# Two decoder blocks on one core: the end of the down matmuls by token halves, padded heads made earlier, the rotary sum on VectorE

### What does this kernel compute?

```python
def rms_norm(x, g):
    xf = x.astype(jnp.float32)
    y = xf * lax.rsqrt(jnp.mean(xf * xf, axis=-1, keepdims=True) + EPS)
    return (y * g.astype(jnp.float32)).astype(x.dtype)
...
def swiglu_2(h, w_gate_up, w_down):
    gu = h @ w_gate_up
    return (jax.nn.silu(gu[..., :D_FF_2]) * gu[..., D_FF_2:]) @ w_down
...
    out = jnp.concatenate([x1 * c - x2 * s, x2 * c + x1 * s, xf[..., ROT_DIM:]], axis=-1)
```

### What does the change do?

In the down stages of FFN 0, 2 and 3, the last five pieces (before: the last two) are taken for the first token half, then for the second; the transposes of the first half's norm are issued ahead of the last four parts. ScalarE makes a square root of a constant into a new tile (`warm`) ahead of the tail, and the weight roundings around the norm are put elsewhere in its order. The projection behind FFN 2 (`kv_v`) takes all eight input tiles for one token half, then for the other. The padded memory heads (`mkz`, `mvz`), the mask's copies and all the zero fills move into the end of FFN 2's up part, in front of `hid_lo(f, 10)`. The rotation drops its matmul with the identity, and VectorE adds the cosine part when it reads the bank. The last output tiles are shared between ScalarE and VectorE.

```diff
@@ -247,6 +247,7 @@
         ones_at = place("ones_at", [P, 76], F32, CB + 7.3125)
         ostat = place("ostat", [P, 3, 12], F32, CB + 7.625)
         minus_half = place("minus_half", [P, 2], F32, CB + 7.78125)
+        warm = place("warm", [P, 4], F32, CB + 7.84375)
         iX = place("iX", [P, GS, P], F32, HB)
         iY = place("iY", [P, GS, P], F32, HB + 6)
         iQ = place("iQ", [P, GS, P], F32, HB + 12)
@@ -262,8 +263,8 @@
 
         kz = place("kz", [P, 2, 2, S], F32, HB + 8)
         vz = place("vz", [P, 2, 2, 2, P], F32, HB + 12)
-        mkz = place("mkz", [P, 4, S], F32, HB + 16)
-        mvz = place("mvz", [P, 2, 4, P], F32, HB + 30)
+        mkz = place("mkz", [P, 4, S], F32, WB + 28)
+        mvz = place("mvz", [P, 2, 4, P], F32, WB + 64)
         q2 = place("q2", [P, 6, S], F32, WB + 8)
         mq1 = place("mq1", [P, 2, S], F32, WB + 14)
         rtmp = [place("rtmp", [P, 2, S], F32, WB + 44 + 2 * i) for i in range(2)]
@@ -272,8 +273,8 @@
         cs = place("cs", [P, 2, S], F32, WB + 54)
         pos = place("pos", [P, S], I32, WB + 42)
         ang = [place("ang", [P, S], F32, WB + 48 + i) for i in range(4)]
-        band_r = place("band_r", [P, 2, S], F32R, WB + 48)
-        ident_r = place("ident_r", [P, P], F32R, WB + 50)
+        band_r = place("band_r", [P, 2, S], F32R, WB + 38)
+        ident_r = place("ident_r", [P, P], F32R, WB + 40)
 
         bank = [ctx.enter_context(nc.psum_tensor(f"bank{i}", [P, 2, S], F32)) for i in range(8)]
         NB = 4
@@ -300,7 +301,7 @@
                   "g_sq", "g_ms", "g_rs", "z_tanh", "seg_raw", "half_set", "g_n", "y_t", "y_hi", "y_lo", "mg_part", "merged", "mg_t", "m_hi", "m_lo", "at_score",
                   "at_max", "at_row", "at_exp", "at_den", "at_p", "at_hi", "sink_up", "band_up", "at_rec", "rope_cs", "zeroed", "mem_heads", "s_step", "gl_sq", "gl_sum",
                   "gl_root", "gl_rs", "picks", "pick_zero", "g_step", "gseg", "ex_done", "ex_free", "gexp", "gdecay", "lev_e", "lev_p", "lev_q", "lev_x", "go_sq",
-                  "go_sum", "go_root", "go_rs", "go_hi", "rope_tab", "rope_sin", "rope_t", "gain_diag", "out_made",
+                  "go_sum", "go_root", "go_rs", "go_hi", "rope_tab", "rope_sin", "rope_t", "gain_diag", "out_made", "out_rest",
                   "out_done"):
             sem(s)
         W = sems
@@ -408,7 +409,9 @@
                     sp.wait_ge(piece_done, q - RAW + 1)
                 sp.dma_start(raw[:, q % RAW, :], w_in[c][:, 1024 * h:1024 * h + 1024]).then_inc(raw_landed[q % RAW], 16)
             for q in range(4):
-                sp.wait_ge(W["out_made"], 8 + 2 * q + 2)
+                sp.wait_ge(W["out_made"], 8 + 2 * q + 2 if q < 2 else 8)
+                if q >= 2:
+                    sp.wait_ge(W["out_rest"], 2 * q - 2)
                 sp.dma_start(out[:, 2 * q:2 * q + 2, :], out_t[:, 2 * q:2 * q + 2, :]).then_inc(W["out_done"], 16)
             sp.wait_ge(W["out_done"], 64)
 
@@ -531,7 +534,8 @@
                         if between and (p, h, s) == (0, 0, 0):
                             between()
 
-            def acc_stage(name, ready, first=None, halfway=None, at=None, lead=0, between=None):
+            def acc_stage(name, ready, first=None, halfway=None, at=None, lead=0, between=None, tail=2):
+
 
                 n = 2 * NUM[name]
 
@@ -551,7 +555,7 @@
                         part(q, 0, d)
                 if lead:
                     ready(n - 1)
-                for q in range(n - 2):
+                for q in range(n - tail):
                     if at and q == at[0]:
                         at[1]()
                     if q >= lead:
@@ -566,11 +570,17 @@
                 pe.wait_ge(split_done, P0[name] + n)
                 ready(n - 1)
                 for d in range(2):
-                    part(n - 2, 0, d)
-                    part(n - 1, 0, d).then_inc(acc_part, 1)
+                    for q in range(n - tail, n):
+                        m = part(q, 0, d)
+                    m.then_inc(acc_part, 1)
+                for q in range(n - tail, n - 2):
+                    part(q, 1, 0)
+                    part(q, 1, 1).then_inc(piece_done, 1)
+                if halfway and tail > 2:
+                    halfway()
                 part(n - 2, 1, 0)
                 part(n - 1, 1, 0).then_inc(acc_part, 1)
-                if halfway:
+                if halfway and tail == 2:
                     halfway()
                 part(n - 2, 1, 1).then_inc(piece_done, 1)
                 part(n - 1, 1, 1).then_inc(piece_done, 1)
@@ -675,7 +685,7 @@
                 if before_down:
                     before_down()
                 acc_stage(f"ffn{f}_down", lambda q: pe.wait_ge(W["ffn_lo"], 11 * f + q // 2 + 1),
-                          lambda: hid_turn(f, 10), halfway)
+                          lambda: hid_turn(f, 10), halfway, tail=2 if f == 1 else 5)
 
             def attention(stage, q_of, k_of, v_of, probs, pt):
 
@@ -730,9 +740,9 @@
                         m = nc.tensor.transpose(quads(bank[4 + 2 * s + d])[:, k, :], xf[:, 4 * d + k, s * P:s * P + P], ident[:])
                     m.then_inc(x_turned, 1)
 
-            ffn(0, x_to_tokens, lambda s, kt: pe.wait_ge(n_lo, 2 * kt + 2), lambda: pe.wait_ge(x_in_done, 4))
-
-            turn("mix", 0, xn)
+            ffn(0, x_to_tokens, lambda s, kt: pe.wait_ge(n_lo, 2 * kt + 2), lambda: pe.wait_ge(x_in_done, 4),
+                lambda: turn("mix", 0, xn))
+
             pair_stage("gate_a", u_hi, u_lo, split_ready("mix"), lambda: turn("mix", 1, xn))
             row_stage("short_cv", u_hi, u_lo)
             row_stage("short_b", u_hi, u_lo)
@@ -1042,13 +1052,21 @@
             first_pair("wo0", u_hi, u_lo, range(6), lambda s, kt: pe.wait_ge(unit_free, on + 2 * s + kt // 3 + 1))
             pe.wait_ge(unit_free, U0["att2"])
             proj_stage("wo0", u_hi, u_lo, None, lambda: turn("ffn2", 0), pairs=(1,))
-            ffn(2, lambda s: turn("ffn2", 1) if s == 0 else None, split_ready("ffn2"))
-
-            turn("kv", 0, xn)
-            def kv_ready(s):
-                pe.wait_ge(n_lo, 16 * SPL["kv"] + 8 * s + 8)
-            nat_piece("kv_v", 0, 0, bank[G0["kv_v"] % 4], h_hi, h_lo, lambda: turn("kv", 1, xn), kv_ready)
-            nat_piece("kv_v", 0, 1, bank[G0["kv_v"] % 4], h_hi, h_lo)
+            ffn(2, lambda s: turn("ffn2", 1) if s == 0 else None, split_ready("ffn2"), None, lambda: turn("kv", 0, xn))
+
+            b = bank[G0["kv_v"] % 4]
+            pe.wait_ge(split_done, P0["kv_v"] + 2)
+            for s in range(2):
+                if s:
+                    turn("kv", 1, xn)
+                for kt in range(KT):
+                    q, c, a = P0["kv_v"] + kt // 4, slice(kt % 4 * S, kt % 4 * S + S), slice(s * P, s * P + P)
+                    pe.wait_ge(n_lo, 16 * SPL["kv"] + 8 * s + kt + 1)
+                    mm(b[:, s, :], h_hi[:, kt, a], w_hi[:, q % HI, c], start=kt == 0 and s == 0, stop=False, skip_group_check=True)
+                    mm(b[:, s, :], h_hi[:, kt, a], w_lo[:, q % RAW, c], start=False, stop=False, skip_group_check=True)
+                    m = mm(b[:, s, :], h_lo[:, kt, a], w_hi[:, q % HI, c], start=False, stop=kt == KT - 1 and s == 1, skip_group_check=True)
+                    if s and kt % 4 == 3:
+                        m.then_inc(piece_done, 1)
             row_stage("kv_k", h_hi, h_lo)
 
             def rotate(n):
@@ -1058,8 +1076,7 @@
                 if n == 0:
                     pe.wait_ge(W["loaded_band"], 32)
                 for t in range(2):
-                    mm(b[:, t, :], ident[:], rtmp[0][:, t, :], start=t == 0, stop=False, skip_group_check=True)
-                    m = mm(b[:, t, :], rot[:], rtmp[1][:, t, :], start=False, stop=t == 1, skip_group_check=True)
+                    m = mm(b[:, t, :], rot[:], rtmp[1][:, t, :], start=True, stop=True)
                 m.then_inc(unit_done, 1)
 
             h2 = HEAD0["att2"]
@@ -1163,8 +1180,7 @@
             heads_out(7)
             wo1_tiles(4, 5)
             proj_stage("wo1", h_hi, h_lo, None, lambda: turn("ffn3", 0), pairs=(1,))
-            ffn(3, lambda s: turn("ffn3", 1) if s == 0 else None, split_ready("ffn3"))
-            turn("out", 0, xn)
+            ffn(3, lambda s: turn("ffn3", 1) if s == 0 else None, split_ready("ffn3"), None, lambda: turn("out", 0, xn))
             turn("out", 1, xn)
 
         @block.scalar
@@ -1277,7 +1293,11 @@
                 if before_down:
                     before_down()
                 hid_hi(f, 10)
-                after(d + 19)
+                if f == 1:
+                    after(d + 19)
+                else:
+                    after(d + 16)
+                    fn(warm[:, f:f + 1], col("eps"), ACT.Sqrt)
 
             def attention(stage, scale, probs):
 
@@ -1326,7 +1346,9 @@
             square("mix", 0)
             root("mix", 0)
             normalised("mix", 0)
+            after(P0["gate_a"] - 5)
             hi_part("mix", 0, "mix_norm")
```

(72 more changed lines are left out.)

### What did one profiled run look like?

How to read it: one execution, slowest core, us unless ns; L and a number is a source line. 1 busy time by engine, 2 the same in 40 slices (tenths; PEclk the granted TensorE clock), 3 DMA queues, 4 the chain that set the end, 5 groups by cost and what they waited for, 6 DMA issues and landing times.

```text
span 1626.1 us, 21724 instructions
## 1 busy us (share of the span) xinstructions
PE 1556.0 (96%) x8686; PEld 1351.0 (83%) x8686; DVE 569.7 (35%) x984; ACT 827.7 (51%) x1292; POOL 1175.6 (72%) x501
## 2 busy tenths in 40 slices
PE   5999989999999999999999999979999988999997
PEld 4888879999888889878878889967888877778886
DVE  3111017457883412331122687552113056421100
ACT  5444364375666445454454873235444365564443
POOL 5888869888668789388877876408887953288893
PEclk9999999999999999999999999999999989999998
DMA  6555545565545455355545542005555532155551
GB/s 220 185 189 196 193 143 187 177 207 191 193 136 187 163 179 192 102 194 185 190 161 191 186 155 78 1 27 181 188 186 193 192 117 68 53 184 189 185 201 44
DMA packets 71860, 259.79 MB, mean 160 GB/s; under 512 B 7984, under 2 KB 8784, under 8 KB 71504
## 3 DMA queue, kind: packets, MB, share of 16 engines
q1 hardware_dynamic: 68832, 249.59, 46.5%
q10 hardware_dynamic: 2928, 8.81, 1.5%
HBM read 257.29 MB, written 1.08 MB: 159 GB/s over the span
## 4 chain that ended last, share of the span: by engine, by line
PE 89%; ACT 5%; DVE 3%; issue 1%; POOL 1%; DMA 0%; ACTq 0%; DVEq 0%
PE bank L512 14%; PE bank L514 14%; PE bank L513 14%; PE bank L541 6%; PE bank L543 6%; PE bank L542 6%; PE bank L482 5%; PE bank L484 5%; PE bank L483 5%; PE bank L651 1%; PE bank L972 1%; PE bank L990 1%; ACT w_hi L1195 1%; PE bank L989 1%; PE bank L1108 1%
## 5 line engine op out<-in xcount | busy, mean ns | idle before, releaser
L421 POOL TENSOR_TENSOR w_lo<-raw,w_hi 128x1024 fp32r<-128x1024 f32 x474 | 1142.8, 2433 | 381.5 <-ACT w_hi L1195 381.1
L1195 ACT ACTIVATE w_hi<-raw 128x1024 fp32r<-128x1024 f32 x474 | 487.6, 1056 | 401.3 <-PE bank L514 178.8
L512 PE MATMUL bank<-w_hi,u_hi 128*128 128x512 f32 x880 | 350.4, 398 | 26.5 <-POOL w_lo L421 18.7
L514 PE MATMUL bank<-w_hi,u_lo 128*128 128x512 f32 x880 | 345.2, 392 | 0.0
L513 PE MATMUL bank<-w_lo,u_hi 128*128 128x512 f32 x880 | 344.7, 392 | 0.0
L512 PEld LDWEIGHTS bank<-w_hi,u_hi 128*128 128x128 f32 x880 | 166.4, 189 | 61.2 <-POOL w_lo L421 19.1
L482 PE MATMUL bank<-u_hi,w_hi 128*128 128x256 f32 x688 | 197.1, 286 | 1.7 <-DVE ones_at L2185 1.7
L514 PEld LDWEIGHTS bank<-w_hi,u_lo 128*128 128x128 f32 x880 | 166.3, 189 | 35.6
L484 PE MATMUL bank<-u_hi,w_lo 128*128 128x256 f32 x688 | 194.6, 283 | 0.0
L483 PE MATMUL bank<-u_lo,w_hi 128*128 128x256 f32 x688 | 194.6, 283 | 0.0
L513 PEld LDWEIGHTS bank<-w_lo,u_hi 128*128 128x128 f32 x880 | 166.6, 189 | 33.0
(11 more groups left out here) (403 smaller groups left out, 2115.2 us busy)
## 6 DMA issues: line engine op xcount, KB each, us to landing
raw<-in_w SPq DMA_DIRECT2D x474, 512.0 KB, 4.4
bc<-acs_scratch ACTq DMA_DIRECT2D x8, 512.0 KB, 5.3
mem_t<-in_mem ACTq DMA_DIRECT2D x2, 1024.0 KB, 7.3
xf<-in_x ACTq DMA_DIRECT2D x2, 512.0 KB, 8.3
out<-out_t SPq DMA_DIRECT2D x4, 256.0 KB, 2.8
lvl<-in_lvl ACTq DMA_DIRECT2D x1, 448.0 KB, 5.3
band<-in_band ACTq DMA_DIRECT2D x1, 256.0 KB, 4.8
tri<-in_tri ACTq DMA_DIRECT2D x1, 192.0 KB, 7.5
```

Source lines behind the costliest of these rows:

```text
L421: nc.gpsimd.tensor_tensor(w_lo[:, q % RAW, :], raw[:, q % RAW, :], w_hi[:, q % HI, :].bitcast(F32), ALU.subtract).then_inc(split_done, 1)
L512: mm(b[:], hi[:, kt, a], w_hi[:, q % HI:q % HI + 2, c], start=kt == 0, stop=False)
L514: m = mm(b[:], lo[:, kt, a], w_hi[:, q % HI:q % HI + 2, c], start=False, stop=kt == KT - 1)
L1195: fn(w_hi[:, q % HI, :], raw[:, q % RAW, :], ACT.Copy).then_inc(hi_made, 1)
```

### How fast was the old version?

| what | value |
|---|---|
| median of 3 runs | 1627.09 us (1626.22 to 1627.51) |
| profiled execution, its own time | 1627.96 us |
| its span | 1626.1 us |
| mean granted TensorE clock | 0.989 |
| busy: TensorE / GpSimd / ScalarE / VectorE | 96% / 72% / 51% / 35% |
| chain of waits: TensorE / ScalarE / VectorE / GpSimd | 89% / 5% / 3% / 1% |
| one down matmul in the chain of waits | 0.23 us |
| end of FFN 0's, FFN 2's, FFN 3's last down matmul | 208.0, 1303.3, 1613.0 us |

### Did it help?

New time over old: 0.9963, so close to no change.

The changed kernel takes 1619.78 us (median of 6 runs, 1619.20 to 1625.16) against 1626.65 us before (6 runs, 1625.70 to 1627.51). The ratio is 0.9963, 95% interval 0.9953 to 0.9973: it is faster, by 6.9 us between the medians, where 14.5 us were forecast.

A forecast was written before the change was run, and what follows sets the result against it. TensorE was taken to bound the kernel (89% of the chain of waits), except at norms between stages. Gains of 2, 7, 3 and 2.5 us made 14.5 us together: 1612.6 us, range 1607.5 to 1618.5.

The forecast's parts named there:

- The wait for the split: At each of three seams, TensorE waits for the last of five pieces' low part: about 0.85 us of new wait.
- The seam behind FFN 2: Behind FFN 2, TensorE's second token half starts at 1311 instead of 1316.66, with 12 fewer matmuls left: gain 7 us.
- The rotations: Each of four rotations loses one of two matmuls for both tiles, 0.87 us, some behind ScalarE's softmax: gain 3 us.
- The end of FFN 0: Behind FFN 0, TensorE's second token half starts about 3 us earlier; a lower clock may take back 1 to 2: gain 2 us.
- The end of the program: First half's output made during the down part, last eight tiles shared between engines: gain 2.5 us.

### Why the forecast had the right sign and half the size

**What the gain consists of.** The main cause is the order of the projection behind FFN 2. With all eight input tiles taken for one token half first, 24 matmuls instead of 12 stand between the two halves' transposes, the second half starts on its first low part instead of its last, and TensorE keeps its clock: 1.00 granted where the old order has 0.50 to 0.82. With that order alone put back, both the grouping and the wait, the kernel took 1625.55 us against 1627.17 for the kernel before on the same chip, so 1.6 us of the 6.9 us were left. The rotation is second: put back alone, it costs 2.3 us by the medians (1622.29 against 1620.03), 3.9 in the traces between FFN 2 and FFN 3. The most visible edit, the last five pieces of the down stages by token halves, contributes nothing net: with two pieces, as before, the kernel took 1619.33 us. In the stretch from FFN 2 to FFN 3, where nearly all of the gain lies, the order brings 6.8 us, the rotation 3.9, and a late GpSimd takes 3.8 away: 6.9 us.

**The wait for the split, forecast at 0.85 us at each of the three ends of a down stage: the step that failed.** All five last pieces must be split before the tail starts, and for the last low part TensorE waited 0.94 us at the end of FFN 0 and of FFN 3, but 3.27 us at the end of FFN 2. The forecast carried FFN 0's pace of rounding and subtracting over to FFN 2, where ScalarE stands 5.8 us at the sines for the rotary tables, GpSimd idles 5.3 us with it, and then runs one subtraction after the other without catching up before the tail. The trace of the kernel before had the same 5.8 and 5.3 us, so this could have been read ahead of the change; there it cost TensorE nothing. Two pieces by halves are wanted late enough not to meet it; five are wanted 8.2 us earlier (a tail of 20 parts instead of 8, at 0.68 us a part). The long wait also lowered the clock, and the next eight matmuls went at 0.43 us or more each instead of 0.23. With the sines moved to a later place, and nothing else, the wait fell to 1.0 us and the time to 1615.37 us, 4.7 us less: that is where the largest missing part of the 14.5 us went. The kernel with late sines but tails of two pieces took 1618.38 us, so the tail does hide 2 to 4 us when it is not made to wait.

**The seam behind FFN 2, forecast 7 us: right in mechanism, too large in sum.** FFN 2 to FFN 3 became 6.9 us shorter, 3.9 of them by the rotation, so 3.0 us are the seam's. The forecast had the projection's second token half start 5.7 us earlier (1311 instead of 1316.66); counted from the start of FFN 2 it started 0.8 us earlier (197.24 against 198.07 us). With the late sines it starts 4.7 us earlier (193.37), and the seam gains 6.8 us, about the forecast: the order's gain was there, and the wait ahead of the tail took more than half of it.

**The rotations, forecast 3 us without the matmul with the identity: held about.** A rotation in the chain of waits at full clock went from 1.73 to 0.87 us, the last one at the lower clock from 3.65 (matmul put back) to 2.05, and VectorE's add costs what its copy did, 0.69 us. The second of the four has left the chain: TensorE waits 0.92 us for ScalarE's softmax right behind it, as the forecast allowed for.

**The end of FFN 0, forecast 2 us:** 1.4 us. In the next stage TensorE starts its second token half 3.0 us earlier in the second trace of the changed kernel (217.29 us against 220.27), as forecast; but seven of its first matmuls then step at 0.43 us, where the kernel before has 0.23, and that takes half of it back, as the forecast allowed for.

**The end of the program, forecast 2.5 us for making the first half's output early and sharing the last tiles:** 0.7 us. Behind the last down matmul 2.8 us fell away, about as forecast; but the stretch from the start of FFN 3 to the last down matmul became 2.2 us longer (186.70 against 184.54), 0.94 by the wait for the split and about 0.8 by the transposes that now stand in it. The forecast had named the wait, but its sum for the end subtracted neither.

**A part that the change does not touch**, FFN 1 to FFN 2, became 0.8 to 1.3 us longer in six traces (427.87 us before, 428.67 to 429.19 after) and 7.5 in the first one. In that one two copies on VectorE, which wait for GpSimd, took 14.4 us instead of 4.7 and held TensorE up; in a repetition of the same kernel they took 4.67. What sets the smaller amount stays open. No kernel isolated the earlier place of the memory heads either.

In the trace of that repetition, which is the second trace meant above, the terms add up: 1.4 - 1.3 + 6.9 + 0.7 = 7.7 us, from 1626.1 to 1618.4.

### What carries over to other kernels?

When work is put earlier to hide a chain, look up in the trace of that very place how far ahead its suppliers are; the lead of one seam says nothing of another, and an engine that stands in program order at an unrelated wait (here two sines) can use the lead up. Where a norm splits a stage into halves, give the first half all the work that does not need the second, and wait tile by tile. Before an edit with a good story is kept, take it alone out of the finished kernel: here the largest one was worth nothing until a second, tiny one stood beside it.

### What did the runs show of the hardware that was not expected?

Cutting one wait of TensorE from 3.3 to 1.0 us, by moving two sines on ScalarE, made the stretch from FFN 2 to FFN 3 shorter by 3.8 us: behind the long wait the granted clock fell (0.66 over the next 5 us), while behind waits of 0.94 us the matmuls kept stepping at 0.23 us. The Trainium skill, in "TensorE: Matmul & The Clock Gate", Part 1, describes a gate that halves the clock of an idle TensorE to 1.2 GHz. The granted 0.50 over 5 us behind FFN 2, with the projection's old order put back, agrees: matmuls of 256 columns step at 0.213 us there, and at 0.12 us where 1.00 is granted.

Copies on VectorE from one on-chip tile to another can wait for GpSimd. The memory heads' four copies took 2.35 to 2.54 us each beside subtractions of 2.40 us, where the kernel before shows 0.28 to 0.42 us for three of them with GpSimd idle, and one copy of 6 partitions took 13.84 us, until a run of twelve subtractions ended. The Trainium skill says in "SBUF — State Buffer", section "Who interferes with whom", that a VectorE copy in a mode that uses both port pairs and a GpSimd instruction take a shared port pair one at a time, the first to start holding it for its whole instruction. The traces agree that they exclude each other, but here one copy waited for several instructions in a row, and not every time: the pair of copies took 4.67 to 4.71 us in six traces with the change and 14.4 in the seventh.

The same exclusion stands behind ScalarE's standstill at the sines. Two of VectorE's operations on the sines' angles took 2.42 and 2.37 us beside two of GpSimd's subtractions, and one of the same form and size 0.29 us when GpSimd had stopped; that is some 4 of the 5.8 us that ScalarE stood. This is read from the second trace of the changed kernel, and no kernel isolated it.
